# First sequence of a two-layer decoder: where its rotary tables are made and kept, and when its first inputs are loaded

## The chip, the cores and the metric

The kernel runs on the eight cores of one Trainium2 chip. Each core has five engines that run lists of instructions of their own: TensorE (PE, matrix products), VectorE (DVE), ScalarE (ACT), GpSimd (POOL) and SyncE (SP, which here only issues DMAs). They meet at semaphores. A core has 16 DMA engines; SyncE's issues go to one queue of them (q1, hardware_dynamic in the profile) and GpSimd's to another (q0, software_dynamic), and both queues share the 16. The metric is the device time of the slowest of the eight cores, in microseconds (us).

## What is computed

Sixteen sequences of 2048 tokens and width 1024 go through two layers; each core has two sequences. Layer 0 mixes with retention, layer 1 with forgetting attention; both attend to 256 memory tokens as well. What matters here is the beginning of layer 0:

```python
h = rmsnorm(x, g_pre_mix[i])
proj = h @ w_in_ret[j]
q, k, v, gate, mq = jnp.split(proj, [...], axis=-1)
q = rotary(q.reshape(B, S, RET_HEADS, RET_HEAD_DIM), positions)
k = rotary(k.reshape(B, S, RET_HEADS, RET_HEAD_DIM), positions)
...
kv = rmsnorm(mem, g_mem) @ w_mem_kv
```

`rmsnorm` multiplies by the reciprocal root of a row's mean square. `rotary` needs the cosine and sine of position times frequency, 64 frequencies for 2048 positions: these are the rotary tables.

## The kernel before

All activations lie transposed, feature on the partition and token along the row. A block is 512 tokens, so a sequence has four blocks of x, each 2 MB, and xT holds all of them in SBUF in float32.

The order of work is written by `make_plan`: it appends items to one list, `P.order`, and every engine's program walks that list and does its own part of each item. So the place of an item in the list is its place in the order of each engine. `P.take(ring, key, ...)` gives a tile out of a ring of tiles and notes which events must have emptied it; `P.open` and `P.weight` do the same for weight slots, whose loads GpSimd issues.

At the start, before: SyncE loads the positions, the constants `cst`, x's block 0, the constants `cin` (identity, mask and decay factors that VectorE casts to bf16, `const` in line 1467), x's block 1, the memory tokens `memT` in eight pieces, and x's blocks 2 and 3. VectorE then makes the tables in two groups of 19 steps (`rot`, line 1511; a group covers two blocks, one on each half of the partitions), and ScalarE takes three sines of each group in `rsin` (line 1282). The angle, scratch and result tiles of group 0 are the three scratch tiles F0 to F2 (the ring `FS`), those of group 1 lie in mixT. SyncE stores each group's three tables to DRAM (`rtab`, line 1815) and loads them back, 16 copies, onto the halves of the partitions that each block needs (line 1824): `cosT` and `sinT`.

The first norm of a block is: eight squares on ScalarE (`nsq`, line 1254) into tiles of `FS`, which TensorE sums over the partitions (`nss`, line 970), Ln and Exp on ScalarE (lines 1246 and 1248), and eight writes of the normalized block to hT on VectorE (`nout`, line 1489). A square waits for its tile, so the first three of block 0 wait until the tables of group 0 have been stored.

`retention` then runs 24 units (head, block), three in flight at different stages; while it runs unit j of the first four, it also does the norm of block j ahead of the unit's projections. For k and q a unit projects on TensorE (line 943), copies out on ScalarE (line 1354), swaps halves by two DMAs on SyncE (line 1833), multiplies by the cosine on GpSimd (line 1727) and by the sine and adds on VectorE (`rope`, lines 1553 and 1557). The gate of a unit (`gate`, lines 1293 to 1297) and its k tokens (line 1361), states (lines 1048, 1571) and v (line 1367) follow within the next unit. With unit 2 come the norm of the memory tokens and their keys and values (`mem_norm`, `mem_kv`, from the weight slots `MW0`). X0 and X1 are two more slots for head 0's gate and head 1's k. hT's second half (blocks 2 and 3) is not written before the norm of block 2.

## Time and profile before

| | us |
|---|---|
| median of three runs | 3768.17 (3765.19 to 3769.29) |
| the profiled execution, its own time | 3772.98 |
| its span on the slowest core (core 1) | 3771.4 |
| spans of the eight cores | 3745.6 to 3771.4 |
| TensorE busy | 3424.1 (91%) |
| ScalarE / VectorE / GpSimd busy | 1747.6 / 1478.2 / 820.4 |
| TensorE's mean granted clock, share of full speed | 0.970 to 0.976 |

The span is cut by the profile into 40 slices of about 94 us. TensorE is busy in nine tenths of nearly all of them; the first has two tenths. What fills the rest of that time the slices don't tell; the timeline shows it instruction by instruction and the DMA view by queue. Times in those views count from the first instruction of the core. A row of the DMA view gives, for the issues in a window, the median from issue to landing.

### The profile page before, as it was taken

The page shows a single profiled execution, that of the slowest core. Times are in us where ns is not written, and L with a number is a line of the kernel's source. Part 1 is how long each engine was busy: PE and PEld are TensorE (multiplying, and loading weights), DVE is VectorE, ACT ScalarE, POOL GpSimd, SP SyncE. Part 2 cuts the span into 40 slices and gives each one's busy share as a digit, 9 for nine tenths or more (in the row PEclk, how much of TensorE's full clock was granted, in tenths as well). Part 3 has the DMA queues.
Part 4 walks back from the last instruction along what each step waited for, and adds up shares of the span by engine and source line. Part 5 has one row for each costly group of instructions (what it writes and reads, how often), then busy time and mean ns, then how long its engine had stood idle before and what let it go on. Part 6 is the DMA issues. An engine that isn't in the chain of part 4 may idle for free.

```text
span 3771.4 us, 60111 instructions; the slowest of 8 cores (3745.6 to 3771.4 us)
## 1 busy us (share of the span) xinstructions
PE 3424.1 (91%) x19120; PEld 1652.8 (44%) x19120; DVE 1478.2 (39%) x2481; ACT 1747.6 (46%) x3212; POOL 820.4 (22%) x1077
## 2 busy tenths in 40 slices
PE   2898899999899999999949988999999998999996
PEld 1454344444444434444415543444444444444442
DVE  3665542432533345232146645314243332541412
ACT  2676632232788853222126765313237888431310
POOL 1364221212100022121125623212120000221211
PEclk9899999999999999999969999999999999999998
DMA  7344055554100204566464421555531001054654
GB/s 191 63 87 79 9 78 71 76 93 70 16 10 13 35 1 65 73 114 118 70 159 80 94 54 24 78 70 76 73 54 16 13 13 32 11 77 72 120 75 86
DMA packets 138797, 246.22 MB, mean 65 GB/s; under 512 B 19520, under 2 KB 21696, under 8 KB 138496
## 3 DMA queue, kind: packets, MB, share of 16 engines
q0 software_dynamic: 94176, 171.48, 32.0%
q1 hardware_dynamic: 44320, 70.89, 6.7%
q8 instruction: 168, 2.75, 0.3%
q14 instruction: 133, 1.09, 0.1%
HBM read 368.17 MB, written 19.92 MB: 103 GB/s over the span
## 4 chain that ended last, share of the span: by engine, by line
PE 77%; ACT 5%; DVE 5%; issue 5%; DMA 5%; SPq 2%; POOL 1%; DVEq 0%; ACTq 0%; POOLq 0%
PE pb L1177 23%; PE pb L1167 23%; PE pb L943 9%; PE pb L1154 5%; PE pb L1112 4%; PE pb L1129 4%; DMA mixT_s<-scrF 2%; PE pb L1102 2%; PE pb L1027 1%; ACT scrB L1305 1%; DMA wr_s<-wall 1%; PE pb L970 1%; ACT rl_s L1276 1%; DVE hT_s L1489 1%; DMA outT<-scrF 1%
## 5 line engine op out<-in xcount | busy, mean ns | idle before, releaser
L1167 PE MATMUL pb<-hT_s,wr_s 128*128 128x512 bf16 x4096 | 890.7, 380 | 7.8 <-DMA wr_s<-wall 7.6
L1707 POOL DMA_DIRECT2D wr_s<-wall x570 | 305.7, 536 | 1993.8 <-PE pb L1177 759.4
L1167 PEld LDWEIGHTS pb<-hT_s,wr_s 128*128 128x128 bf16 x4096 | 400.8, 98 | 495.0 <-issue 17.0
L1437 ACT ACTIVATE scrB<-pb 128x512 bf16<-128x512 f32 x512 | 304.8, 597 | 571.0 <-PE pb L1167 546.5
L1305 ACT ACTIVATE scrB<-pb 128x512 bf16<-128x512 f32 (+3 forms) x1024 | 485.8, 545 | 118.3 <-PE pb L1132 46.9
L1177 PE MATMUL pb<-mixT_s,wr_s 128*128 128x512 bf16 x2048 | 461.6, 379 | 1.7 <-DMA wr_s<-wall 1.7
L1177 PE MATMUL pb<-u2hi_s,wr_s 128*128 128x512 bf16 x2048 | 454.9, 379 | 0.7 <-DMA wr_s<-wall 0.7
L1443 ACT ACTIVATE scrB<-pb 128x512 bf16<-128x512 f32 x128 | 76.4, 597 | 778.3 <-DVE hT_s L1692 778.3
L1154 PE MATMUL pb<-scrB,u2hi_s 128*128 128x512 bf16 x960 | 335.2, 352 | 53.4 <-ACT scrB L1305 40.6
L1692 DVE CAST hT_s<-pb 128x512 bf16<-128x512 f32 x128 | 82.5, 686 | 728.2 <-PE pb L1177 728.2
L1177 PEld LDWEIGHTS pb<-mixT_s,wr_s 128*128 128x128 bf16 x2048 | 200.3, 98 | 243.8 <-issue 2.7
L1177 PEld LDWEIGHTS pb<-u2hi_s,wr_s 128*128 128x128 bf16 x2048 | 200.4, 98 | 242.5 <-issue 1.2
L943 PE MATMUL pb<-mixT_s,u2hi_s 128*128 128x512 bf16 x1024 | 245.6, 384 | 0.5 <-DVE mixT_s L1612 0.5
L943 PE MATMUL pb<-hT_s,wr_s 128*128 128x512 bf16 x832 | 213.1, 400 | 23.0 <-ACT scrF L1354 12.3
L1687 DVE TENSOR_TENSOR u2hi_s<-scrB 128x512 bf16<-128x512 bf16 x256 | 118.7, 466 | 278.9 <-ACT scrB L1437 278.8
L1129 PE MATMUL pb<-rsd,u2hi_s 68*128 68x512 bf16 (+3 forms) x640 | 220.4, 353 | 5.1 <-DVE small_s L1644 4.9
L1687 DVE TENSOR_TENSOR mixT_s<-scrB 128x512 bf16<-128x512 bf16 x256 | 142.9, 558 | 193.4 <-ACT scrB L1437 192.9
L1721 POOL TENSOR_TENSOR xT_s<-xT_s,scrF 128x512 f32<-128x512 f32 x112 | 139.5, 1266 | 332.7 <-DVE scrF L1501 332.7
L1677 DVE TENSOR_TENSOR mixT_s<-pb,rl_s 64x512 bf16<-64x512 f32 x128 | 88.2, 689 | 314.1 <-ACT rl_s L1279 313.9
L1489 DVE SCALAR_TENSOR_TENSOR hT_s<-xT_s,cst_s,rsd 128x512 bf16<-128x512 f32 x224 | 153.0, 746 | 92.4 <-ACT rsd L1248 92.4
L1501 DVE SCALAR_TENSOR_TENSOR scrF<-hT_s,cst_s,pb 128x512 f32<-128x512 bf16 x224 | 164.3, 742 | 52.5 <-DMA outT<-scrF 36.6
L1154 PEld LDWEIGHTS pb<-scrB,u2hi_s 128*128 128x128 bf16 x960 | 94.2, 98 | 185.8 <-issue 135.4
(189 smaller groups left out, 4087.6 us busy)
## 6 DMA issues: line engine op xcount, KB each, us to landing
wr_s<-wall POOLq DMA_DIRECT2D x570, 256.0 KB, 4.1
mixT_s<-scrF SPq DMA_DIRECT2D x192, 128.0 KB, 2.3
outT<-scrF SPq DMA_DIRECT2D x64, 256.0 KB, 4.0
u2hi_s<-wall POOLq DMA_DIRECT2D x62, 256.0 KB, 6.2
xT_s<-xT SPq DMA_DIRECT2D x4, 2048.0 KB, 24.0
xT_s<-xT SPq DMA_DIRECT2D x32, 256.0 KB, 5.6
mixT_s<-wall POOLq DMA_DIRECT2D x22, 256.0 KB, 8.6
u2hi_s<-rtab SPq DMA_DIRECT2D x32, 128.0 KB, 4.6
```

What stands on the lines that cost most here:

```text
L943: ins = pe.matmul(pb[:], lhsT=wu[:, k, :], rhs=src(k), start=k == 0, stop=k == NCH - 1)
L1112: ins = pe.matmul(bank[:], lhsT=wu[:, k, :], rhs=hT[:, k, bsl(b)], start=k == 0, stop=k == 7)
L1129: ins = pe.matmul(sc[:, 0:wd], lhsT=at("kx", s, p)[0:68, hh, tsl(kt)], rhs=qx(("qx", s, p, qb))[0:68, hh, BLK - wd:BLK], start=True, stop= ...
L1154: pe.matmul(ob[:, BLK - wd:BLK], lhsT=v, rhs=at("fp", s, i - AHEAD)[:, 0:wd], start=kt == 0, stop=fox_last(tile)).then_inc(*M.at("fpv", (s ...
L1167: ins = pe.matmul(pb[:], lhsT=wu[:, k, :], rhs=hT[:, k, bsl(b)], start=k == 0, stop=k == 7)
L1177: ins = pe.matmul(acc[b][:], lhsT=wu[:, k, :], rhs=u2T(f, b), start=f == 0, stop=f == 31)
L1305: act.activation(out=pt[:, 0:wd], in_=at("fs", s, i)[:, 0:wd], func=AF.Exp, scale=0.125).then_inc(*M.at("fex", (s, i)))
L1437: act.activation(out=r[:], in_=at("up", *k)[:], func=AF.Relu).then_inc(*M.at("relu", tuple(k)))
L1489: dve.scalar_tensor_tensor(out=hT[:, c, bsl(db)], in0=xT[:, c, bsl(b)], scalar=gcol(gi, l, c), in1=at("nrs", s, l, gi, b)[:], op0=ALU.mult ...
L1501: dve.scalar_tensor_tensor(out=t[:], in0=y, scalar=gcol(gi, l, oc), in1=rs, op0=ALU.mult, op1=ALU.mult).then_inc(*M.at("tst", (s, l, gi, b ...
L1687: dve.tensor_tensor(out=u2T(f, b), in0=r[:], in1=r[:], op=ALU.mult).then_inc(*M.at("u2", tuple(k)))
L1707: pool.dma_start(out=buf[slot], in_=wall_d[wall_idx[unit]]).then_inc(*M.at(f"w_{slot}", n, 16))
```

## The change

For the first sequence the tables are made in hT's second half (eight tiles HR0 to HR7) instead of in the scratch tiles. They are not stored to DRAM: SyncE copies them from there to `cosT` and `sinT`, as soon as the sines are done, and the writes of the norms of blocks 2 and 3 to that half wait for these copies. Group 0 is made ahead of the casts of `cin`; eight steps of group 1 come ahead of the first norm's writes, seven more behind the rotation of the first unit's q, the last four behind the writes of block 1's norm. That norm moves from the beginning of unit 1 to the end of unit 0. The sines of group 1 stand behind it, ahead of unit 0's gate. The squares of blocks 0 to 2 get the eight tiles of the ring `JS` in mixT. The ones that sum squares are set by a memset instead of a cast.

On SyncE `cst` is loaded in two parts, the second (masks and k's decay) behind `cin`, the positions of group 1 move behind x's block 0, and `memT` is one issue. X's blocks 2 and 3 move to GpSimd, behind the rotation of the first q, with the four memory weight tiles between them; X0 and X1 are loaded at the start. The second sequence and its tables are unchanged.

The diff without some hunks that only rename a semaphore for the split constants:

```diff
@@ -329,6 +329,8 @@
             ring = GB[l] if gi == 2 and b < 2 else FH if (s, l, gi, b) in normed else FS
+            if (s, l, gi) == (0, 0, 0) and b < 3:
+                ring = JS
             P.take(ring, ("nsq", s, l, gi, b, c), ("nss", (s, l, gi, b, c)))
@@ -411,11 +413,18 @@
         if i == 0:
-            P.take(PI, ("posi", s, g), ("rot", (s, g, "k2")))
-            ring = ("S0", "S1", "T0") if s == 0 and g == 1 else FS
+            P.take((f"HR{6 + g}",) if s == 0 else PI, ("posi", s, g), ("rot", (s, g, "k2")))
             for j, name in enumerate(("ang", "kf", "y0")):
-                P.take(ring, (name, s, g), (f"rtab{j}_{g}", s))
+                P.take((f"HR{3 * g + j}",) if s == 0 else FS, (name, s, g), (f"rtab{j}_{g}", s))
         P.add("rot", s, g, i)
+
+    def tables(g, first):
+
+        for i in range(first, len(ROT_STEPS)):
+            rot(0, g, i)
+        P.add("rsin", 0, g)
+        P.add("rtab", 0, 2 * g)
+        P.add("rtab", 0, 2 * g + 1)
 
@@ -502,6 +511,15 @@
                 P.add("rope", s, "q", h, b)
+            if s == 0 and j == 0:
+                P.add("load", 2)
+                P.open(MW0, ("mem0", 0), ("cbf", "all"))
+                P.add("load", 3)
+                for i in range(8, 15):
+                    rot(0, 1, i)
+                norm(s, l, 0, [1])
+                normed.add((s, l, 0, 1))
+                tables(1, 15)
 
@@ -723,30 +741,36 @@
     P.open(("W0", "W1", "W2"), "start")
+    P.open(("X0", "X1"), ("retention", 0))
+    P.add("pre",)
     P.add("pos", 0, 0)
+    P.add("const", "cst")
+    P.add("load", 0)
     P.add("pos", 0, 1)
-    P.add("const",)
-    for b in range(NBLK):
-        P.add("load", b)
-        if b == 0:
-            P.add("cin",)
-            P.open(MW0, ("mem0", 0), ("cbf", "ones"))
-        if b == 1:
-            P.add("memT", 0)
-    for g in range(2):
-        for i in range(len(ROT_STEPS)):
-            rot(0, g, i)
-        P.add("rsin", 0, g)
+    P.add("cin",)
+    P.add("const", "mask")
+    P.add("load", 1)
+    P.add("memT", 0)
+    for i in range(len(ROT_STEPS)):
+        rot(0, 0, i)
+    P.add("ccast",)
+    for i in range(8):
+        rot(0, 1, i)
+    norm(0, layers[0], 0, [0])
+    normed.add((0, layers[0], 0, 0))
+    P.add("rsin", 0, 0)
+    P.add("rtab", 0, 0)
+    P.add("rtab", 0, 1)
     for s in range(n_seq):
         for l in layers:
             if l % 2 == 0:
                 before = [("dn", (s - 1, layers[-1], 1, 7, 3))] if s else []
-                for b in range(NBLK):
-                    P.add("rtab", s, b)
                 if s:
+                    for b in range(NBLK):
+                        P.add("rtab", s, b)
                     P.add("memT", s)
                     P.open(MW0, ("mem0", s), *before)
-                P.open(("X0", "X1"), ("retention", s), *before)
+                    P.open(("X0", "X1"), ("retention", s), *before)
                 retention(s, l)
@@ -839,6 +863,8 @@
         buf["Z0"] = mix_flat[:, 11264:12288].bitcast(F32)
+        for i in range(8):
+            buf[f"HR{i}"] = hT[:, i, 1024:2048].bitcast(F32)
         buf["E0"] = u2hi[:, 7168:8192].bitcast(F32)
@@ -912,7 +938,7 @@
                 return xt_sem(3, b, c), (s, l - 1, 3, b, c)
-            return f"xin{b}", s
+            return f"xpool{b}" if s == 0 and b >= 2 else f"xin{b}", s
 
...
@@ -1464,18 +1491,24 @@
 
+            def before_all():
+                dve.memset(cbf[:, 0, :], 1.0).then_inc(*M.at("ones", 0))
+                dve.memset(mvaug[:].rearrange("p l a b c -> p (l a b c)"), 1.0).then_inc(*M.at("mvset", 0))
+
             def const():
                 w.wait_ge("cin", 0)
-                for i, off in enumerate((I_ONES, I_IDENT, I_NEG)):
-                    dve.tensor_copy(out=cbf[:, i, :], in_=cin_s[:, off:off + 128]).then_inc(*M.at("cbf", i))
+                for i, off in enumerate((I_IDENT, I_NEG)):
+                    dve.tensor_copy(out=cbf[:, 1 + i, :], in_=cin_s[:, off:off + 128]).then_inc(*M.at("cbf", i))
                 dve.tensor_copy(out=qdb[:].rearrange("p h m -> p (h m)"), in_=cin_s[:, I_QD:I_QD + 768]).then_inc(
-                    *M.at("cbf", "ones"))
-                dve.memset(mvaug[:].rearrange("p l a b c -> p (l a b c)"), 1.0).then_inc(*M.at("mvset", 0))
+                    *M.at("cbf", "all"))
 
             def nout(s, l, gi, b, c0):
                 db = b if gi == 0 else b % 2
                 w.wait_ge("nrs", (s, l, gi, b, "exp"))
                 before = prev_mlp(s, l)
+                if (s, l, gi) == (0, 0, 0) and b >= 2:
+                    for i in range(NBLK):
+                        w.wait_ge(f"rope{i}", 0)
                 for c in (c0, c0 + 1):
...
@@ -1710,6 +1746,11 @@
                         load_weights(n)
+                elif kind == "load" and k[0] >= 2:
+                    b, = k
+                    w.wait_ge("rsum", (0, "q", 0, 0))
+                    pool.dma_start(out=xT[:, :, bsl(b)], in_=xT_d[0][:, :, bsl(b)].rearrange("c p t -> p c t")).then_inc(
+                        *M.at(f"xpool{b}", 0, 16))
                 elif kind == "tail":
@@ -1779,10 +1820,11 @@
                 if kind == "const":
-                    sp.dma_start(out=cst[:], in_=cst_d).then_inc(*M.at("cst", 0, 16))
+                    part = slice(C_U, NCST) if k[0] == "cst" else slice(0, C_U)
+                    sp.dma_start(out=cst[:, part], in_=cst_d[:, part]).then_inc(*M.at(k[0], 0, 16))
                 elif kind == "cin":
                     sp.dma_start(out=cin_s, in_=cin_d).then_inc(*M.at("cin", 0, 16))
-                elif kind == "load":
+                elif kind == "load" and k[0] < 2:
                     b, = k
@@ -1798,9 +1840,7 @@
                         w.wait_ge("dn", (s - 1, layers[-1], 1, 7, 3))
-                    for c in range(NCH):
-                        ins = sp.dma_start(out=memT[:, c, :], in_=memT_d[s, c])
-                        ins.then_inc(*M.at("memT", s, 16))
+                    sp.dma_start(out=memT, in_=memT_d[s].rearrange("c p m -> p c m")).then_inc(*M.at("memT", s, 16))
                 elif kind == "pos" or kind == "rot" and k[0] > 0 and k[2] == 0:
@@ -1808,7 +1848,7 @@
                                      in_=pos_d[s:s + 1, bsl(2 * g + i)].broadcast_to([64, BLK])).then_inc(*M.at(f"pos{g}", s, 16))
-                elif kind == "rsin":
+                elif kind == "rsin" and k[0] > 0:
                     s, g = k
@@ -1818,10 +1858,14 @@
                     g, p0 = b // 2, 64 * (b % 2)
-                    for j in range(3):
-                        w.wait_ge(f"rtab{j}_{g}", s)
+                    for j, name in enumerate(("ang", "kf", "y0")):
+                        if s > 0:
+                            w.wait_ge(f"rtab{j}_{g}", s)
+                        else:
+                            w.wait_ge("sin", (s, g, (2, 0, 1)[j]))
+                    tables = [at(name, s, g) if s == 0 else rtab_d[s, g, j] for j, name in enumerate(("ang", "kf", "y0"))]
                     for q0, dst, j in ((0, cosT, 0), (64, cosT, 0), (0, sinT, 1), (64, sinT, 2)):
-                        ins = sp.dma_start(out=dst[q0:q0 + 64, bsl(b)], in_=rtab_d[s, g, j][p0:p0 + 64, :])
+                        ins = sp.dma_start(out=dst[q0:q0 + 64, bsl(b)], in_=tables[j][p0:p0 + 64, :])
                         ins.then_inc(*M.at(f"rope{b}", s, 16))
```

The first place is SyncE's list at the start, in which all loads of the queue and the tables' transfers stand. Before:

```order
L1809 DMA rl_s<-pos 64x512 x2
L1809 DMA rsd<-pos 64x512 x2
L1782 DMA cst_s<-cst 128x1124
L1787 DMA xT_s<-xT 128x8x512
L1784 DMA mixT_s<-cin 128x1152
L1787 DMA xT_s<-xT 128x8x512
L1802 DMA mixT_s<-memT 128x256 x8
L1787 DMA xT_s<-xT 128x8x512 x2
L1815 DMA rtab<-scrF 128x512 [waits sin]
L1815 DMA rtab<-scrF 128x512 x2
L1815 DMA rtab<-mixT_s 128x512 [waits sin]
L1815 DMA rtab<-mixT_s 128x512 x2
```

After:

```order
L1849 DMA hT_s<-pos 64x512 x2
L1824 DMA cst_s<-cst 128x350
L1829 DMA xT_s<-xT 128x8x512
L1849 DMA hT_s<-pos 64x512 x2
L1826 DMA mixT_s<-cin 128x1152
L1824 DMA cst_s<-cst 128x774
L1829 DMA xT_s<-xT 128x8x512
L1843 DMA mixT_s<-memT 128x8x256
L1868 DMA u2hi_s<-hT_s 64x512 [waits sin]
L1868 DMA u2hi_s<-hT_s 64x512 x7
L1877 DMA mixT_s<-scrF 64x512 [waits raw]
```

The stores to rtab and x's blocks 2 and 3 are gone from it, the part of cst, the positions of group 1 and memT stand elsewhere, and the copies for blocks 0 and 1 (u2hi from hT) stand behind memT.

The second place is VectorE from the end of the tables to the second norm, where L1489 (before) and L1522 (after) are the first norm's writes, L1553 and L1557 (L1586 and L1590) the rotation. Before:

```order
L1546 TENSOR_TENSOR mixT_s<-mixT_s 128x512 [waits rot]
L1544 TENSOR_SCALAR mixT_s<-mixT_s 128x512 [waits rot]
L1489 SCALAR_TENSOR_TENSOR hT_s<-xT_s,cst_s,rsd 128x512 [waits nrs,xin0]
L1489 SCALAR_TENSOR_TENSOR hT_s<-xT_s,cst_s,rsd 128x512 x7
L1553 TENSOR_TENSOR mixT_s<-mixT_s,u2hi_s 128x512 [waits rope0,S0]
L1557 TENSOR_TENSOR u2hi_s<-mixT_s 128x512 [waits rt2,rt1]
L1553 TENSOR_TENSOR mixT_s<-mixT_s,u2hi_s 128x512 [waits S1]
L1557 TENSOR_TENSOR mixT_s<-mixT_s 128x512 [waits rt2,rt1]
```

After:

```order
L1568 SCALAR_TENSOR_TENSOR hT_s<-hT_s 128x512 [waits rot] x2
L1571 TENSOR_SCALAR hT_s<-hT_s 128x512 [waits rot]
L1522 SCALAR_TENSOR_TENSOR hT_s<-xT_s,cst_s,rsd 128x512 [waits nrs,xin0]
L1522 SCALAR_TENSOR_TENSOR hT_s<-xT_s,cst_s,rsd 128x512 x7
L1586 TENSOR_TENSOR mixT_s<-mixT_s,u2hi_s 128x512 [waits rope0,S0]
L1590 TENSOR_TENSOR u2hi_s<-mixT_s 128x512 [waits rt2,rt1]
L1586 TENSOR_TENSOR mixT_s<-mixT_s,u2hi_s 128x512 [waits S1]
L1590 TENSOR_TENSOR mixT_s<-mixT_s 128x512 [waits rt2,rt1]
L1573 TENSOR_SCALAR hT_s<-hT_s 128x512 [waits rot]
L1579 TENSOR_TENSOR hT_s<-hT_s 128x512 [waits rot]
```

Of group 1 only eight steps stand ahead of the first writes now; its next steps follow the first rotation, ahead of block 1's writes.

The third place is ScalarE from the copies of the first k and q to the second unit's k; L1254 (L1281) are the squares, L1246 and L1248 (L1273 and L1275) Ln and Exp, L1293 to L1297 (L1320 to L1324) the gate. Before:

```order
L1354 ACTIVATE scrF<-pb 128x512 [waits pk]
L1354 ACTIVATE scrF<-pb 128x512 [waits pq]
L1367 ACTIVATE u2hi_s<-pb 128x512 [waits pv]
L1254 ACTIVATE scrF<-xT_s 128x512 [waits xin1]
L1254 ACTIVATE scrF<-xT_s 128x512 [waits rt1,S0]
L1254 ACTIVATE scrF<-xT_s 128x512 [waits rt1,S1]
L1254 ACTIVATE scrF<-xT_s 128x512 [waits nss] x5
L1246 ACTIVATE rsd<-pb,cst_s 128x512 [waits nss]
L1248 ACTIVATE rsd<-rsd 128x512 [waits nrs]
L1293 ACTIVATE u2hi_s<-pb 128x512 [waits pg]
L1295 ACTIVATE u2hi_s<-u2hi_s,cst_s 128x512 [waits e1]
L1297 ACTIVATE u2hi_s<-u2hi_s 128x512 [waits e1]
```

After:

```order
L1394 ACTIVATE u2hi_s<-pb 128x512 [waits pv]
L1281 ACTIVATE mixT_s<-xT_s 128x512 [waits xin1]
L1281 ACTIVATE mixT_s<-xT_s 128x512 x7
L1273 ACTIVATE rsd<-pb,cst_s 128x512 [waits nss]
L1275 ACTIVATE rsd<-rsd 128x512 [waits nrs]
L1311 ACTIVATE hT_s<-hT_s 128x512 [waits rot]
L1313 ACTIVATE hT_s<-hT_s 128x512 [waits sin]
L1314 ACTIVATE hT_s<-hT_s 128x512
L1320 ACTIVATE u2hi_s<-pb 128x512 [waits pg]
L1322 ACTIVATE u2hi_s<-u2hi_s,cst_s 128x512 [waits e1]
L1324 ACTIVATE u2hi_s<-u2hi_s 128x512 [waits e1]
L1381 ACTIVATE scrF<-pb 128x512 [waits pk]
```

The sines of group 1 (L1311 to L1314) stand between block 1's norm and the gate, and the squares wait for x alone.

## Rows read from the trace of the kernel before

**Rows 1.** Chain that ended last, 0 to 60 us: start, length, what.

```profile
25.31 15.32 SPq L1787
...
40.75 17.25 DMA rtab<-scrF
```

**Rows 2.** Timeline, 0 to 60 us, SyncE's issues: start, length, queue, line, op.

```profile
3.58 0.84 SPq L1782 DMA_DIRECT2D cst_s<-cst  x1
4.46 0.79 SPq L1787 DMA_DIRECT2D xT_s<-xT  x1
5.29 3.45 SPq L1784 DMA_DIRECT2D mixT_s<-cin  x1
8.78 2.12 SPq L1787 DMA_DIRECT2D xT_s<-xT  x1
10.94 13.79 SPq L1802 DMA_DIRECT2D mixT_s<-memT  x8
```

**Rows 3.** DMA issues in short windows: count, KB, median us to landing.

```profile
xT_s<-xT SPq DMA_DIRECT2D x1, 2048.0 KB, 16.6
cst_s<-cst SPq DMA_DIRECT2D x1, 562.0 KB, 11.1
...
xT_s<-xT SPq DMA_DIRECT2D x1, 2048.0 KB, 20.6
mixT_s<-cin SPq DMA_DIRECT2D x1, 576.0 KB, 17.9
...
mixT_s<-memT SPq DMA_DIRECT2D x1, 128.0 KB, 21.0
...
xT_s<-xT SPq DMA_DIRECT2D x1, 2048.0 KB, 32.0
```

**Rows 4.** DMA queues in 0:10, 10:24, 24:45: packets, MB, share of engines' time.

```profile
q0 software_dynamic: 331, 0.61, 54.6%
...
q1 hardware_dynamic: 1805, 4.18, 91.8%
...
q1 hardware_dynamic: 2364, 3.50, 57.0%
```

**Rows 5.** Timeline, VectorE: constants, second table group, first norm's writes.

```profile
23.67 0.55 DVE L1471 CAST qdb_s<-mixT_s 128x768 bf16<-128x768 f32 x1
...
37.27 0.42 DVE L1525 CAST mixT_s<-rsd 128x512 f32<-128x512 int32 x1
...
48.89 0.43 DVE L1544 TENSOR_SCALAR mixT_s<-mixT_s 128x512 f32<-128x512 f32 x1
...
66.28 5.39 DVE L1489 SCALAR_TENSOR_TENSOR hT_s<-xT_s,cst_s,rsd 128x512 bf16<-128x512 f32 x8 [16.96 <-ACT rsd L1248]
```

**Rows 6.** Timeline, ScalarE: table loads and the first norm's squares.

```profile
37.43 1.28 ACT L1284 ACT_TABLE_LOAD   x1 [37.43 <-DVE scrF L1544]
...
58.07 2.43 ACT L1254 ACTIVATE scrF<-xT_s 128x512 bf16<-128x512 f32 x4 [6.79 <-DMA rtab<-scrF]
...
63.40 1.28 ACT L1246 ACT_TABLE_LOAD   x1 [0.81 <-PE pb L970]
```

**Rows 7.** Timeline, end of unit 0 to the squares of block 2.

```profile
80.22 0.69 DVE L1557 TENSOR_TENSOR mixT_s<-mixT_s 128x512 f32<-128x512 f32 x1 [0.17 <-DVE mixT_s L1553]
...
84.50 0.58 ACT L1293 ACTIVATE u2hi_s<-pb 128x512 f32<-128x512 f32 x1
84.77 5.39 DVE L1489 SCALAR_TENSOR_TENSOR hT_s<-xT_s,cst_s,rsd 128x512 bf16<-128x512 f32 x8 [3.85 <-ACT rsd L1248]
...
85.99 0.63 ACT L1297 ACTIVATE u2hi_s<-u2hi_s 128x512 f32<-128x512 f32 x1
...
90.98 0.60 ACT L1354 ACTIVATE scrF<-pb 128x512 f32<-128x512 f32 x1 [4.37 <-PE pb L943]
...
93.84 0.39 PE L1048 MATMUL pb<-u2hi_s 128*128 128x128 bf16 x4
...
97.30 4.25 ACT L1254 ACTIVATE scrF<-xT_s 128x512 bf16<-128x512 f32 x8
```

More of the change, by code:

```diff
@@ L1015, in kt @@
                 tp = spot("kt", s, h, b)
+                w.wait_ge("cbf", "all")
                 w.wait_ge("rsum", (s, "k", h, b))
@@ L1587, in dve_program @@
             for kind, *k in P.order:
-                if kind == "cin":
+                if kind == "pre":
+                    before_all()
+                elif kind == "ccast":
                     const()
```

7 lines of the change are left out of this document (4 added, 3 removed).

## The prediction

> **What bounds the kernel now.** I went to the start of the trace, since the change touches nothing behind the first retention units, and read it in four views: the chain of work that ended last, the DMA issues with their time to landing, the DMA queues' shares, and the timeline. The chain of the first 60 us holds no compute: it runs along SyncE's DMA issues and ends in a store of a rotary table to DRAM, issued at 40.75 and taking 17.25 us [rows 1], so to 58.0. It is that slow because the same queue still carries x: its last block is issued at 25.31 [rows 1] and lands 32.0 us later, at 57.3 [rows 3]. The first norm's squares wait for that store, because they use the three scratch tiles in which the tables were made: they start at 58.07 [rows 6], though x's first block was there at 21.1 (issued at 4.46, 16.6 us to landing) [rows 2, 3]. The first normalized tile is written at 66.28 [rows 5]. TensorE can project nothing before that. So in this stage each us by which that write moves is a us of the end, until another wait stands later.
>
> The queues decide what can be early. While x streams alone, SyncE's queue moves 4.18 MB in 91.8% of 14 us: 325 GB/s. Weights, which are cast on the way, move 0.61 MB in 54.6% of 10 us: 112 GB/s of written bytes [rows 4]. The 16 DMA engines are shared, so a weight byte costs three times an x byte.
>
> **Part 1: the first norm no longer waits for the stored tables.** The squares of blocks 0 to 2 get tiles of their own and the tables live in hT's second half. What is late next is VectorE, which must now do the first table group (19 steps), three casts of the constants in cin, and eight steps of the second group ahead of the first write. The casts wait for cin. Before, cin is issued at 5.29 and takes 17.9 us, 23.2 [rows 2, 3]. After, 387 KB of cst stand behind it instead of ahead: 0.40 MB at 325 GB/s, 1.2 us less. But the two weight tiles X0 and X1 (0.52 MB) are now loaded at the start: at 112 GB/s 4.7 us more of the same engines. So cin lands at 23.2 - 1.2 + 4.7 = 26.7. The first table group is not later: cst landed at 3.58 + 11.1 = 14.7 [rows 2, 3] even whole, and the 19 steps of a group take 12.05, 0.634 each with the gaps (second group, 37.27 to 48.89 + 0.43 [rows 5]), so it ends at 26.75 at the latest, as cin lands. The casts ran from cin's landing, 23.2, to 23.67 + 0.55 = 24.2 [rows 5]: 1.0, with one more of them. Eight steps are 8 x 0.634 = 5.1. The first write is thus at 26.7 + 1.0 + 5.1 = 32.8. ScalarE's side just hides under it: x's first block lands at 21.1 - 2.0 (0.66 MB less ahead of it) + at most 4.7 = 23.8, and squares to first write took 58.07 to 66.28, 8.2 [rows 5, 6]: 32.0 at the latest. Gain up to here: 66.28 - 32.8 = **33.5 us**. The upper end is 4.7 more, if the early weights take no turn from cin; a lower one is in the rivals.
>
> **Part 2: tables copied from SBUF, behind x and the memory tokens.** The store to DRAM and its reload go. The eight copies for blocks 0 and 1 are issued when the first sines are done, but stand on SyncE's queue behind x's second block (8.78 + 20.6 + 4.7 = 34.1) and memT, 1.05 MB; with memT in it that queue moved 3.50 MB in 57.0% of 21 us, 292 GB/s [rows 2 to 4], so 3.6 us: 37.7. Four copies are 0.52 MB more: 40 to 41. The first rotation on GpSimd would want them about 39.6, and VectorE takes its result some 3 us later, so I put this at nothing. If memT took as long as its last piece did before (issued in the 13.79 us from 10.94, 21.0 to landing: 45 [rows 2, 3]), the second norm would be 3.5 late.
>
> **Part 3: three more table loads on ScalarE.** A load stands ahead of the sines at 37.43 and of the Ln at 63.40, 1.28 us each [rows 6]: they are in different sets. Before, all sines come ahead of all norms. After, one group comes between the first norm and the second, and the other between the second norm and the gate, which makes three loads more. The first of them is the second norm's Ln: its first write is at 84.77 [rows 7] - 33.5 + 1.3 = 52.5. VectorE would be ready just before: the rotation ends at 80.22 + 0.69 - 33.5 = 47.4 [rows 7], and seven table steps at 0.634 make 51.8. Gain left: 32.2.
>
> **Part 4: the second group's sines stand ahead of the first gate.** On ScalarE they are placed before the gate's exponentials, the copies of the next k and q, and the k tokens; they wait for the last four table steps, which VectorE does after the eight writes. 52.5 + 5.4 for the writes [rows 7] + 4 x 0.634 = 60.4; load and three sines 3.2 (from 37.43 to just ahead of the store that they release at 40.75 [rows 1, 6]): 63.6; the load back 1.3; gate 2.1 (84.50 to 85.99 + 0.63 [rows 7]): 67.0; two evictions like that at 90.98, 1.2 with the gap: 68.2; and from the state matmuls to the squares of block 2 93.84 to 97.30, 3.5 [rows 7]: 71.7. Before, write to squares took 97.30 - 84.77 = 12.5; now 19.2. TensorE finishes the two projections in that time and then waits. Cost: **6.7**, gain left 97.30 - 71.7 = **25.6 us**. Nobody behind gives it back: from there ScalarE, VectorE and TensorE run the same list. If TensorE's work hides part of it (the projections took some of the 12.5 before), the cost could be 0.
>
> The Trainium skill weighs against this part: "ScalarE: Activation LUTs", What ACT_TABLE_LOAD costs, counts about 2.66 us for every switch, a drain included. The trace doesn't agree: from the load's start at 37.43 to the store behind the third sine at 40.75 there are 3.3 us, which three sines and 2.66 would overfill. By the page, three more switches on the path would cost 4.1 more, and the time would be 3746.7.
>
> **Part 5: x's blocks 2 and 3 and the first memory weights on GpSimd's queue.** They are issued once the first q is rotated, at 47.4 plus GpSimd's own three steps, about 49. Alone on the engines block 2 takes 2.1 MB / 325 GB/s = 6.5 us, to 56; four weight tiles at 112 GB/s 9.4, to 66; block 3 to 72. Block 2 is wanted at 71.7, block 3 and the weights later still. So nothing is lost at that rate. No row shows an x load issued by GpSimd; the other bound is the longest landing of an x block on SyncE, 32.0 us [rows 3]: 81, or 9.6 us late. I take the first, since that 32.0 stood behind another block and weights. GpSimd has nothing to do before the second unit's k is out at 67.6, so its issuing costs nothing; SyncE's copies of the second unit share engines with block 3 meanwhile; VectorE's next norm, at about 78, leaves them room.
>
> The rest (memT in one issue, the ones by memset, cst in two parts) is off the path. Sequence 2 keeps its order, and every ring of tiles comes out at the same turn.
>
> **Sum.** 33.5 - 1.3 - 6.7 = 25.6 us. The profiled execution took 3772.98 with a span of 3771.4; this gives 3747.4 for it. It lies 4.8 above the median of the three runs, 3768.17, and the difference carries over: **3742.5 us**.
>
> **Rivals.**
> - Late loads: block 2 lands after 32 us, and the first table copies late with memT. For it speaks that all cores load at once; against it, that the queues are empty by then. 9.6 + 3.5 back: 3755.6. Chance 0.16.
> - The sines cost nothing on the path, or the early weights do not hold up cin: 6.7 or 4.7 more, 3736 to 3738, both 3731. Against it: ScalarE's list is strictly in order. Chance 0.16.
> - The change does not do what it says: the first norm still waits for traffic, or block 2 takes about 48 us from its issue, and the gain is a new wait of the same length: 3768. Chance 0.04.
> - Slower: block 2's 1024 rows are issued by GpSimd and land so slowly that the squares of block 2 come later than before. The point is a landing 48 us after issue (49 + 48 = 97, as against 97.30 [rows 7]), one and a half times the longest in the trace; at 60 us the third norm is 12 late: 3780. Chance 0.04.
>
> **How the numbers follow.** The forecast has 0.60. The range goes from both gains of the second rival, 3731, to the late loads of the first, 3757. About 0.2% (7.5 us) is what a measurement of this kernel can tell from no change. Forecast and the first two rivals are faster by more: 0.92; within it 0.04; slower 0.04.
>
> **What would show it.** Right: first write of hT near 33 us; no store to rtab in the first 100 us; two table loads by the sines and one by the gate's exponential between 52 and 68; squares of block 2 near 72 with the engine waiting for VectorE before, not for a DMA. Wrong: squares of block 2 released by the x load on GpSimd's queue; the first rotation released by the copies from hT; cin's casts well off 26.7; or cores whose start is 25 us earlier and whose end is not.

## The result, and the profile of the changed kernel

The changed kernel is faster: the ratio of its time to that of the kernel before is 0.9948, with a 95% interval from 0.9936 to 0.9959. That is 19.6 us of 3768 (15.4 to 24.1); the forecast was 25.6. The median of its five executions is 3747.3 us (3746.3 to 3756.0); the forecast was 3742.5, and its range reached from 3731 to 3757. A second comparison, in a later set of runs, gave 0.9937 (0.9921 to 0.9952), 23.7 us.

In some executions the four cores of one die, or of both, run at a lower granted clock and take longer; all times here leave those dies and executions out.

The time is that of the slowest of eight cores, which is not always the same one and scatters by several us. For effects of a few us I use the mean span of the cores as well, die by die: 3760.1 us before (65 dies, standard error 0.5) and 3738.8 after (19 dies, 0.7). The change takes 21.3 us from it.

The start of the slowest core after, in the order of the forecast. ScalarE's timeline (start, length, engine, line, operation; in brackets the idle time ahead and what ended it), which answers to [rows 6, 7]:

```profile
24.63 4.27 ACT L1281 ACTIVATE mixT_s<-xT_s 128x512 bf16<-128x512 f32 x8
...
31.15 1.28 ACT L1311 ACT_TABLE_LOAD   x1
32.45 0.63 ACT L1311 ACTIVATE hT_s<-hT_s 128x512 f32<-128x512 f32 x1
...
47.14 1.28 ACT L1273 ACT_TABLE_LOAD   x1 [0.60 <-PE pb L996]
48.44 0.69 ACT L1273 ACTIVATE rsd<-pb,cst_s 128x512 f32<-128x512 f32 x1
...
58.27 1.28 ACT L1311 ACT_TABLE_LOAD   x1 [8.43 <-DVE hT_s L1577]
...
60.83 0.61 ACT L1314 ACTIVATE hT_s<-hT_s 128x512 f32<-128x512 f32 x1
61.46 1.28 ACT L1320 ACT_TABLE_LOAD   x1
62.75 0.60 ACT L1320 ACTIVATE u2hi_s<-pb 128x512 f32<-128x512 f32 x1
```

The squares of block 0 start at 24.63, no longer at 58.07 behind a store of tables. The sines' loads stand at 31.15 and 58.27, the second norm's logarithm at 47.14, the gate's exponential at 61.46. Ahead of 58.27 ScalarE waits 8.43 us for VectorE's last table step: that is the place of the second group's sines in its list.

VectorE's timeline, which answers to [rows 5, 7]:

```profile
25.72 0.36 DVE L1501 CAST cbf_s<-mixT_s 128x128 bf16<-128x128 f32 x2 [2.09 <-DMA mixT_s<-cin]
...
31.53 5.38 DVE L1522 SCALAR_TENSOR_TENSOR hT_s<-xT_s,cst_s,rsd 128x512 bf16<-128x512 f32 x8
42.45 0.69 DVE L1586 TENSOR_TENSOR mixT_s<-mixT_s,u2hi_s 128x512 f32<-128x512 f32 x1 [5.54 <-DMA mixT_s<-scrF]
...
50.35 5.38 DVE L1522 SCALAR_TENSOR_TENSOR hT_s<-xT_s,cst_s,rsd 128x512 bf16<-128x512 f32 x8
...
67.18 1.08 DVE L1604 SCALAR_TENSOR_TENSOR small_s<-small_s,pb 128x128 f32<-128x128 f32 x3
77.42 0.69 DVE L1586 TENSOR_TENSOR mixT_s<-mixT_s,u2hi_s 128x512 f32<-128x512 f32 x1 [9.16 <-DMA mixT_s<-scrF]
...
80.36 6.28 DVE L1522 SCALAR_TENSOR_TENSOR hT_s<-xT_s,cst_s,rsd 128x512 bf16<-128x512 f32 x8
```

The three rows at L1522 are the first writes of the norms of blocks 0, 1 and 2. The row to stop at is 77.42: here VectorE waits 9.16 us for the swap copies of the second unit (`mixT_s<-scrF`), and the third norm's writes stand behind that rotation in its list. The kernel before has no such wait; there the rotation follows the states at once, and the writes wait for ScalarE's factors:

```profile
96.11 0.69 DVE L1553 TENSOR_TENSOR mixT_s<-mixT_s,u2hi_s 128x512 f32<-128x512 f32 x1
...
103.81 5.39 DVE L1489 SCALAR_TENSOR_TENSOR hT_s<-xT_s,cst_s,rsd 128x512 bf16<-128x512 f32 x8 [4.69 <-ACT rsd L1248]
```

The DMA view of the changed kernel says why; first the swaps of unit 0 (39 to 42 us), then each queue's share of the engines' time and the swaps of unit 1 (66 to 68), then x's blocks 2 and 3 on GpSimd's queue (count, KB each, us from issue to landing):

```profile
mixT_s<-scrF SPq DMA_DIRECT2D x4, 128.0 KB, 2.3
...
q0 software_dynamic: 122, 0.50, 72.5%
q1 hardware_dynamic: 104, 0.18, 27.6%
...
mixT_s<-scrF SPq DMA_DIRECT2D x2, 128.0 KB, 9.8
...
xT_s<-xT POOLq DMA_DIRECT2D x1, 2048.0 KB, 12.6
...
xT_s<-xT POOLq DMA_DIRECT2D x1, 2048.0 KB, 25.8
```

The same copy lands in 2.3 us while SyncE's queue alone moves data, and in 9.8 us while block 3, issued at 50.66 and landed at 76.5, streams on the other queue. The Trainium skill has the rule ("DMA: Bandwidth & Descriptors", Issuing engines are not separate DMA queues): transfers started by SyncE and by GpSimd run on the same 16 engines and interleave. The trace agrees (72.5 and 27.6% of the engines' time from 66 to 68 us), and gives the price.

### The profile page after: what moved, and what is told of

Its sections match the earlier page's. It is cut to its first block, busy times and chain, and to the rows that moved or that the text cites. A ratio compares the mean times of both kernels' runs of the same rounds, so it can differ in the third digit from the quotient of the medians.

```text
span 3747.2 us, 60073 instructions; the slowest of 8 cores (3727.7 to 3747.2 us)
## 1 busy us (share of the span) xinstructions
PE 3430.7 (92%) x19120; PEld 1656.3 (44%) x19120; DVE 1478.5 (39%) x2481; ACT 1750.5 (47%) x3215; POOL 823.2 (22%) x1079
## 4 chain that ended last, share of the span: by engine, by line
PE 77%; DVE 6%; DMA 5%; ACT 5%; issue 5%; POOL 1%; SPq 1%; DVEq 0%; ACTq 0%; POOLq 0%
PE pb L1204 23%; PE pb L1194 23%; PE pb L969 9%; PE pb L1181 5%; PE pb L1139 4%; PE pb L1156 4%; DMA mixT_s<-scrF 2%; PE pb L1129 2%; ACT scrB L1332 1%; PE pb L1054 1%; DMA wr_s<-wall 1%; DVE hT_s L1522 1%; PE pb L996 1%; ACT rl_s L1303 1%; DMA outT<-scrF 1%
## 5 line engine op out<-in xcount | busy, mean ns | idle before, releaser
L1522 DVE SCALAR_TENSOR_TENSOR hT_s<-xT_s,cst_s,rsd 128x512 bf16<-128x512 f32 x224 | 153.8, 750 | 66.2 <-ACT rsd L1275 66.2
```

Source lines behind the costliest of these rows:

```text
L1522: dve.scalar_tensor_tensor(out=hT[:, c, bsl(db)], in0=xT[:, c, bsl(b)], scalar=gcol(gi, l, c), in1=at("nrs", s, l, gi, b)[:], op0=ALU.mult ...
```

## The experiments

Their results in one table. The third norm's gain is its first write in the kernel before (102.5) minus that in the kernel named, both as means over the cores of one profile; the end's gain is 3760.1 minus the mean span, with its standard error. Where two runs are of one kernel, the write is the second's and the spans are pooled.

| kernel | second norm's first write | third norm's first write | third norm's gain | end's gain |
|---|---|---|---|---|
| changed kernel | 50.5 | 79.8 | 22.7 | 21.3 ± 0.9 |
| squares_only (cores 4 to 7, in both kernels) | 76.9 | 96.1 | 6.6 | 4.9 ± 2.3 |
| x_on_sync | 63.2 | 90.2 | 12.3 | 11.3 ± 1.1 |
| xw_late, xw_late_b | 49.4 | 79.3 | 23.2 | 22.6 ± 1.2 |
| x3_late | 50.5 | 77.5 | 25.1 | 22.8 ± 1.5 |
| sines_early | 57.5 | 77.2 | 25.3 | 25.3 ± 1.1 |
| sines2 | 53.3 | 73.4 | 29.1 | 28.6 ± 1.6 |
| x3_sines2, x3_sines2_b | 53.4 | 73.2 | 29.3 | 28.9 ± 1.0 |
| norm1_first | 41.8 | 74.3 | 28.2 | 28.6 ± 1.4 |
| norm1_x2 | 41.5 | 73.5 | 29.0 | 27.5 ± 1.1 |

The last two columns agree within 2.3 us in every row, whatever was moved. The second norm's write foretells less: in sines_early it comes 7 us later than in the changed kernel, and the end 4 us sooner.

**One part alone: squares_only.**

```diff
+            if (s, l, gi) == (0, 0, 0) and b < 3:
+                ring = JS
             P.take(ring, ("nsq", s, l, gi, b, c), ("nss", (s, l, gi, b, c)))
```

> The kernel before with one part of the change alone: the first norms' squares of blocks 0 to 2 get tiles of their own; the order, the loads and the stored tables stay as before. Theory A (after the store, the next late thing is ScalarE's order, in which all six sines stand ahead of the squares and end at 51.3): the squares start at about 51.3 instead of 58.07, the first write is at about 59.5 instead of 66.28, and the rotation still finds its tables (reload issued at 59.3, landing near 62.5); 6.8 us earlier throughout, about 3760 against 3767. Theory B (the store of the tables was the only wait, and the tiles alone bring most of the change): first write near 49, about 17 us earlier, 3750. Theory C (tables by DRAM are the next wait and nothing comes of it): the first write is earlier but the rotation is released by the reload as late as before, 3767.

ScalarE's timeline on core 6:

```profile
50.17 0.61 ACT L1289 ACTIVATE mixT_s<-mixT_s 128x512 f32<-128x512 f32 x1
50.69 4.25 ACT L1256 ACTIVATE mixT_s<-xT_s 128x512 bf16<-128x512 f32 x8
```

Theory A. The squares follow the sixth sine without a gap. Tiles of their own buy 6.6 us at the third norm; the rest comes of the change's other parts together.

**One part undone: x_on_sync.**

```diff
     P.add("memT", 0)
+    P.add("load", 2)
+    P.add("load", 3)
...
-                elif kind == "load" and k[0] < 2:
+                elif kind == "load":
```

> The changed kernel with one part undone: x's blocks 2 and 3 are loaded on SyncE's queue right behind the memory tokens, as a queue in order, and not by GpSimd behind the first rotation. Theory A (the queue is served in order, and the copies of the tables stand behind 4.18 MB more at 325 GB/s, 12.9 us): the copies land near 52 instead of 38, the first rotation starts near 52 instead of 38.75, the second norm's first write comes at 62 to 65 instead of 50.5, and 9 to 14 us of the gain go: about 3750 on the mean span. Theory B (the copies are interleaved with x's packets or the engines are free enough): the first rotation less than 4 us later and under 4 us lost.

GpSimd's timeline on the slowest core of that run:

```profile
53.21 2.48 POOL L1763 TENSOR_TENSOR mixT_s<-scrF,u2hi_s 128x512 f32<-128x512 f32 x2 [48.84 <-DMA u2hi_s<-hT_s]
```

Theory A: the first rotation waits for the table copies until 53, not 38.75, and half of the change's gain is gone. Where x's later blocks are queued is worth 10 us.

**The early weights: xw_late and xw_late_b.**

```diff
-    P.open(("X0", "X1"), ("retention", 0))
+    P.open(("X0", "X1"), ("retention", 0), ("cbf", 0))
```

> The changed kernel with the two weight tiles X0 and X1 loaded only when the constants have been cast (about 25), and not at the start. Theory A (the forecast's price for them: they take 4.7 us of the DMA engines from cin): cin lands at 21 to 22 instead of 25.7 and x's block 0 at about 21 instead of 23.3; the first write then follows VectorE's steps alone, at 29.5 to 30 instead of 31.53. Theory B (the weights take no turn from cin): cin and block 0 land within 0.7 us of where they did, and the first write stays within 0.5 us of 31.5. In both, the two tiles now share the engines with x's block 1 and the memory tokens, so the copies of the first tables may land up to 4 us later; the end moves by less than 3 us either way (3744 to 3750).

> The run xw_late once more, for a second trace of its first 60 us. Theory A (the two early weight tiles take turns from cin, and what a later load of them gives is taken back by the next wait, the copies of the tables): cin lands near 21 to 23 instead of 25.7, the first write is at 28 to 29.5 instead of 31.1 (mean of the cores), GpSimd's first rotation is still released by the table copies at 37 to 39, VectorE waits about 8 us for it instead of 5.5, and the second norm's first write is less than 1.5 us earlier than 50.5. Theory B (the 2.5 us at the first write were the run's own): first write back at 30.5 to 31.5.

cin's landing, the changed kernel first and then this one:

```profile
mixT_s<-cin SPq DMA_DIRECT2D x1, 576.0 KB, 16.8
...
mixT_s<-cin SPq DMA_DIRECT2D x1, 576.0 KB, 14.2
```

Two lines of VectorE in the second run:

```profile
28.37 5.38 DVE L1522 SCALAR_TENSOR_TENSOR hT_s<-xT_s,cst_s,rsd 128x512 bf16<-128x512 f32 x8
41.12 0.69 DVE L1586 TENSOR_TENSOR mixT_s<-mixT_s,u2hi_s 128x512 f32<-128x512 f32 x1 [7.37 <-DMA mixT_s<-scrF]
```

Theory A of the second run in both halves; the first run's 4.7 us, the forecast's price, was too much. The weights do take turns from cin, 2.6 us, and the first write comes 2.6 us sooner (mean 28.5 for 31.1). But the first rotation does not (first at 40.2 to 42.5 on the eight cores, 40.8 to 42.8 in the changed kernel): on six cores the table copies release it (on seven in the changed kernel), and VectorE waits 2 us longer.

**The swaps beside block 3: x3_late.**

```diff
                 P.add("load", 2)
                 P.open(MW0, ("mem0", 0), ("cbf", "all"))
-                P.add("load", 3)
...
+            if s == 0 and j == 1:
+                P.add("load", 3)
...
-                    w.wait_ge("rsum", (0, "q", 0, 0))
+                    w.wait_ge("rsum", (0, "q", 0, b - 2))
```

> The changed kernel with one move: the load of x's block 3 stands behind the rotation of the second unit's q on GpSimd's queue instead of right behind block 2 and the memory weights. Theory A (the part of the gain that is missing at the third norm went into unit 1's swap copies, which share the DMA engines with x's block 3): the swaps of unit 1, issued near 67, land in 2.3 to 5 us instead of 9.3 to 9.8; the rotated q is done near 76 and the third norm's first write comes near 77 instead of 80.4 (mean over the cores 76.5 instead of 79.8); block 3 lands before its squares at about 99, so that the fourth norm is earlier by the same 3 to 4 us, and the end comes at about 3744 against 3747.3. Theory B (the third norm is late for another reason, VectorE's own list or the norm's chain through TensorE): the swaps land sooner and the third norm's first write moves by less than 1 us; the time stays at 3747. Theory C (the load only moves the collision on): the third norm is 3 to 4 us earlier, but block 3 or the swaps of unit 2 are late by as much, and the fourth norm does not move.

The swaps of unit 1, and VectorE:

```profile
mixT_s<-scrF SPq DMA_DIRECT2D x4, 128.0 KB, 2.8
```

```profile
70.42 0.69 DVE L1587 TENSOR_TENSOR mixT_s<-mixT_s,u2hi_s 128x512 f32<-128x512 f32 x1 [2.60 <-DMA mixT_s<-scrF]
...
76.58 5.39 DVE L1523 SCALAR_TENSOR_TENSOR hT_s<-xT_s,cst_s,rsd 128x512 bf16<-128x512 f32 x8 [3.14 <-ACT rsd L1276]
```

Theory A at this place: the rotation is done 3 us before the norm's factors, which now set the write, 2.4 us sooner in the mean. From the squares to the write it takes 6.7 us on each of the eight cores, 7.4 to 11.9 in the changed kernel. TensorE's granted clock is no rival here: from 50 to 75 us it is 0.69 in this run and 0.68 in the changed kernel, on the slowest core of each. At the fourth norm 1.9 of the 2.4 us is left, and at the end 1.5 ± 1.5. That the collision delays the third norm is shown; that it costs the end its 2.4 us is not shown by this run alone.

**The place of the second sines: sines_early and sines2.** In both, eight of the second group's remaining steps stand behind the first norm's writes, and three behind the first rotation. In the first, the sines stand behind two of block 1's squares; in the second, behind all eight:

```diff
-                for i in range(8, 15):
+                for i in range(16, len(ROT_STEPS)):
                     rot(0, 1, i)
-                norm(s, l, 0, [1])
+                for kind, *k in sorted(norm_groups(s, l, 0, 1), key=lambda g: ("sq", "ss", "out").index(g[0])):
+                    if kind == "ss" and k[-1] == 0:
+                        P.add("rsin", 0, 1)
+                    norm_do(kind, *k)
                 normed.add((s, l, 0, 1))
-                tables(1, 15)
+                P.add("rtab", 0, 2)
+                P.add("rtab", 0, 3)
...
+    for i in range(8, 16):
+        rot(0, 1, i)
```

> The changed kernel with the second table group moved: eight of its remaining steps behind the first norm's writes, where VectorE waits 5.5 us for the first swaps, the last three behind the first rotation, and its sines on ScalarE between the squares and the logarithm of block 1, with the sine table still loaded (two table loads fewer). Theory A (the forecast's: the sines ahead of the gate hold the path by about 6.7 us): the second norm's first write moves from 50.35 to about 52.4, since sines and steps stand ahead of it; the gate, the copies of k and q and the squares of block 2 no longer wait for the last table steps; the squares of block 2 come at 64.5 to 66 instead of 70.4. The swaps of unit 1 then start near 61, still beside the weights and block 3, so the third norm's first write comes at 74 to 77 instead of 80.4, and the end at about 3742 to 3745. Theory B (the sines are hidden behind TensorE's projections and cost nothing): the squares of block 2 stay within 1 us of 70.4 or come later by the 2 us of the second norm, and the time stays at 3747 to 3749. Theory C (collision on the DMA engines sets this stage): the squares of block 2 are 4 to 6 us earlier, but the third norm's first write stays within 1.5 us of 80.4, released by the swaps.

> As the run sines_early, with its slip mended: there the sines of the second table group stood behind the first two of block 1's eight squares, so the other six waited for VectorE's last table step and the second norm's first write came at 57.5 (mean of the cores) and not at 52.4; from that write to the squares of block 2 it took 12.4 us, as in the kernel before. Here all eight squares come first, then the sines, then the logarithm. Theory A (the sines ahead of the gate cost 6.7 to 7.5 us on the path): the second norm's first write at 52 to 53, the squares of block 2 some 12.5 us behind it, at 64.5 to 66 instead of 70.4, released by nothing but the list; the third norm's first write, with the swaps of unit 1 beside the weights and block 3, at 72 to 77 instead of 79.8. Theory B (the sines are hidden): squares of block 2 within 1 us of 70.4. On the mean span of the cores A gives 3 to 7 us less than the changed kernel's 3739.

ScalarE in sines2:

```profile
42.96 4.25 ACT L1287 ACTIVATE mixT_s<-xT_s 128x512 bf16<-128x512 f32 x8
48.86 0.63 ACT L1317 ACTIVATE hT_s<-hT_s 128x512 f32<-128x512 f32 x1 [1.65 <-DVE hT_s L1583]
...
50.74 1.28 ACT L1279 ACT_TABLE_LOAD   x1
...
53.35 0.58 ACT L1326 ACTIVATE u2hi_s<-pb 128x512 f32<-128x512 f32 x1
...
65.86 4.25 ACT L1287 ACTIVATE mixT_s<-xT_s 128x512 bf16<-128x512 f32 x8
```

From the second norm's first write to the squares of block 2 it takes 20.3 us in the changed kernel (means 50.45 and 70.70), 12.7 in sines2 (53.3 and 66.0) and 12.5 in the kernel before (83.5 and 96.0). So the sines' place costs 7.6 to 7.8 us there: theory A, a little more than the 6.7 forecast. sines_early shows it from the other side: its second norm is 7 us later than the changed kernel's, and its squares of block 2 come no later (70.5 for 70.7). It met none of its theories whole: the second norm was expected at 52.4 and came at 57.5, the squares stayed as theory B has it, and the end is 4.0 ± 1.3 us sooner, as theory A has it. Its swaps, issued from 64.8 on and landing in 6.9 us, no longer hold up the third norm: from squares to write it takes 6.7 to 7.0 us on all cores. Together with x3_late, which takes the same wait away by other means, the end is 3.1 ± 1.1 us sooner than in the changed kernel; so the 2.6 us lost at the third norm most likely do reach the end.

**Both: x3_sines2.** The diffs are those of x3_late and sines2.

> The runs x3_late and sines2 in one: block 3's load behind unit 1's rotation, and the second group's sines between block 1's squares and its logarithm. If the two costs (sines ahead of the gate, swaps beside block 3) are independent: squares of block 2 at 64.5 to 66, the third norm's first write 6.5 us behind them, at 71 to 72.5 instead of 79.8 (x3_late alone 77.5), and the mean span some 6 to 8 us under the changed kernel's 3739. If they are one wait, seen twice: not better than the better of the two, 77.

> The run x3_sines2 once more for its time, which rested on few executions. From its trace (third norm's first write at 73.1, as sines2 alone has 73.4): 3730 to 3732 on the mean span of the cores, the slowest core near 3742, 0.9925 to 0.994 of the kernel before, which is 5 to 7 us under the changed kernel. If block 3's load beside the swaps costs something behind the third norm after all, it is 2 us or more under sines2 (3731.5).

The two are not independent: 73.2 at the third norm against 73.4 for sines2 alone, and 28.9 against 28.6 at the end. From squares to write it takes 9.1 us in the changed kernel (70.7 to 79.8), 6.5 in the kernel before (96.0 to 102.5) and 7.4 in sines2 (66.0 to 73.4): with the sines out of the way the swaps are issued sooner, from 60.5 on and not from 66.75, and though they still land in 9.2 us, less than 1 us of their wait is left. x3_sines2 is at 0.9917 of the kernel before (0.9901 to 0.9932; sines2 alone 0.9931, 0.9909 to 0.9953), and 7.6 ± 1.1 us under the changed kernel on the mean span (3731.2 against 3738.8), a little more than expected. No kernel of the study is faster, but sines2 and norm1_first can't be told from it.

**A different order: norm1_first and norm1_x2.** Block 1's norm stands right behind block 0's; in the second, block 2's load is back behind the first rotation.

```diff
...
+    for i in range(8, 15):
+        rot(0, 1, i)
+    norm(0, layers[0], 0, [1])
+    normed.add((0, layers[0], 0, 1))
...
```

> The changed kernel in another order, to see how much the first stage still holds: block 1's whole norm stands right behind block 0's, ahead of the first rotation; seven of the second group's steps lie between the two norms' writes, the last four behind the first rotation; its sines stand on ScalarE behind the copy of unit 1's q; block 2 of x is issued by GpSimd as soon as the first table copies have landed, and the memory weights and block 3 behind unit 1's rotation. If TensorE waits for VectorE and ScalarE in this stage and for nothing else: the second norm's first write at 41 to 43 instead of 50.5, the first rotation 3 to 5 us later than before, squares of block 2 at 58 to 64, the third norm's first write at 66 to 70 instead of 79.8, and 8 to 12 us less at the end, 3727 to 3731 on the mean span against 3739. Rival (something else is behind it, such as the table copies of the second group, which must be out of hT before the third norm may write there, or swaps beside block 2): the third norm's first write at 74 or later and under 5 us less at the end.

> The run norm1_first with x's block 2 issued behind the first rotation again, as in the changed kernel, so that the first swaps don't share the engines with it. In norm1_first the first swaps of unit 0 landed 10 us after issue and the first rotation came at 53.6; TensorE waited there for the k tokens, which stand ahead of the next q in its list; and the third norm's writes waited for the copies of the second tables out of hT. If the shared engines were the cause of both: the first rotation at 46 to 50, TensorE's wait for the k tokens 1 to 3 us instead of 4.8, the sines of the second group from about 56 instead of 61, the copies out of hT by 66, the third norm's first write at 67 to 70 instead of 74.3, and the mean span at 3725 to 3728 instead of 3731.5. If block 2, now landing near 60, or VectorE's list is the bound: third norm's first write at 72 or later and no gain over sines2 (3731.5).

For norm1_x2 the rival held: third norm's first write at 73.5, and no gain over sines2 (3732.6). For norm1_first it held at the third norm (74.3) but not at the end, which is 7.3 ± 1.5 us sooner than the changed kernel's, where the rival had under 5 and the other theory 8 to 12. In norm1_first VectorE's third norm, in norm1_x2 ScalarE's squares of block 2:

```profile
75.81 5.39 DVE L1528 SCALAR_TENSOR_TENSOR hT_s<-xT_s,cst_s,rsd 128x512 bf16<-128x512 f32 x8 [9.00 <-DMA u2hi_s<-hT_s]
```

```profile
66.63 4.27 ACT L1287 ACTIVATE mixT_s<-xT_s 128x512 bf16<-128x512 f32 x8 [3.65 <-DMA xT_s<-xT]
```

The second norm is 9 us earlier than in the changed kernel, and the third comes no sooner than in sines2: in the one it waits for the second tables' copies out of hT, in the other for block 2, issued only at 54.20 behind the first rotation.

**The changed kernel again: after_again.**

> The changed kernel once more, unaltered, for its later course. In its first profile the mean gain of the eight cores over the kernel before is 25 us from 400 to 1650 us and 21 at the end; 2 us go at the start of the second sequence and 2 near 3200 to 3300. Theory A (the loss belongs to the change, which brings the cores to those two stages in another position): the same loss of 3 to 5 us between 1650 and 3500 shows again. Theory B (it is spread from execution to execution): the gain at the end lies within 2 us of that at 1650, about 24 to 26.

On the first profile the mean gain of the cores falls from 25.0 at 1650 us to 21.0 at the end; on this one it is 22.7 at 1650 and 23.1 at the end. (Gain is read at the same ScalarE instruction, counted from the end of the list.) So the late loss is not the change's: theory B, though at 23.1 the gain lies under the 24 to 26 expected. In both profiles the gain rises again behind the third norm, from 22.6 and 21.7 us at 150 us to 25.4 and 23.4 at 400: one profile's gain at one point is no better than 1 to 2 us.

## Why the prediction was right or wrong

**What bounds the start: right.** The first norm waited for the stored tables and the queue that carried them; with that gone the first write moved by 34.8 us (66.28 to 31.53; 34.1 in the mean of the cores; forecast 33.5).

**Part 1: right, one term too large.** cin was cast at 25.72, forecast 26.7. The early weights cost cin 2.6 us (xw_late_b), not 4.7. The second rival's gain from it, 4.7 at the end, did not come: of those 2.6 us 0.6 are left at the third norm, since the next wait, the table copies, takes the rest.

**Part 2: right, without a margin.** The copies released the first rotation at 38.75, on the slowest core 0.4 us behind the copied k (38.34). The prediction had this release among its signs of being wrong; it cost too little to be one. Its own landing, 40 to 41, was a slip: 37.7 and 0.52 MB at its 292 GB/s make 39.5. xw_late_b shows that this wait is next; x_on_sync, that behind two blocks of x it would have cost 10.

**Part 3: too cautious.** The second norm was written at 50.35, forecast 52.5. ScalarE had it ready at 49.85 in spite of its table load; the write followed VectorE's seven steps, and the rotation ahead of them ended at 45.48, not 47.4. The load is 1.28 us, and the next activation starts 0.02 us behind it (47.14 and 48.44); at 61.46 a load itself starts 0.02 us behind the sine ahead of it (60.83 + 0.61). The Trainium skill's 2.66 us a switch ("ScalarE: Activation LUTs", What ACT_TABLE_LOAD costs) is again not what the trace shows. That the time the prediction gave by it, 3746.7, lies so near the measured 3747.3 is chance.

**Part 4: right, 1 us too small.** The sines, with the table steps that they wait for, stand ahead of the gate and cost 7.6 to 7.8 us, forecast 6.7; sines2 takes them away and 7.3 ± 1.7 us of the end with them. Squares of block 2: 70.38, forecast 71.7; the gain there was 25.3 in the mean of the cores, forecast 25.6. That these agree so closely is partly luck: the second norm gained 33.1 instead of 32.2, and the sines took as much more.

**Part 5: here it failed.** "VectorE's next norm, at about 78, leaves them room", I wrote of the swaps of unit 1. I gave the loads of block 2, the weights and block 3 their rates, and put the swaps' cost at nothing, as if small copies on the other queue landed in their usual time. They took 9.8 us instead of 2.3; block 2 landed at 60.2 (forecast 56), which no engine waited for, and block 3 at 76.5 (72). So the sum ended one wait too early: "Nobody behind gives it back" was claimed from the squares of block 2 on, and the gain fell from 25.3 there to 22.7 at the third norm's write. x3_late, with block 3 out of the swaps' way, has 25.1. These 2.6 us are of the size to be most of the 4.3 that are missing from the end's 21.3. (The late case in this part is off by a little too: 81 lies 9.3 behind 71.7, not 9.6.)

**The carry-over: unfounded, though the gain doesn't hang on it.** I took the profiled execution's 4.8 us above the median as something that would stay. On the mean span that execution was typical (3759.9, over all executions 3760.1); only its slowest core was far out. After the change the two profiled executions, 3748.7 and 3743.0, lie 1.4 above and 6.0 below the median of their sets. Up to the squares of block 2 the sum made on the slowest core's trace held for the cores' mean; which core is slowest at the end, and by how much, scatters by several us and can't be worked out from one trace.

**The rivals.** Late loads did not come (block 2 landed 12.6 us after issue, not 32), nor did the slower case; the sines were not free. The forecast's order of events held, with one wait too few. Of its signs of being wrong one more came in part: cores whose start is 25 us earlier and whose end is 21.

**What stays open.** Of the 4.3 us, 2.6 are the swaps by the trace at the third norm. How much of that the end keeps is known only roughly: taking the swaps' wait away brought 1.5 ± 1.5 us there in x3_late, 4.0 ± 1.3 in sines_early, whose order differs in more than that. The other 1.7 are within what the runs can tell.

## What to carry to other kernels

Give each small copy that a compute engine waits for a landing time beside the loads that you move next to it, not its landing time alone: here 9.8 us for 2.3. Follow a gain to the first point behind which all engines run the same list with the same waits (here the third norm) and price every edit there, since what is won ahead of it can be taken by the next wait. On several cores, forecast their mean, and set the slowest core's scatter apart.

## What the runs showed of the hardware

VectorE and GpSimd hold each other up. In norm1_x2, on the slowest core, VectorE's eight writes and one of its steps stand beside GpSimd's additions:

```profile
41.72 7.42 DVE L1528 SCALAR_TENSOR_TENSOR hT_s<-xT_s,cst_s,rsd 128x512 bf16<-128x512 f32 x8 [1.32 <-ACT rsd L1281]
...
54.91 3.06 DVE L1583 TENSOR_SCALAR hT_s<-hT_s 128x512 f32<-128x512 f32 x1
```

```profile
42.19 3.10 POOL L1774 TENSOR_TENSOR mixT_s<-scrF,u2hi_s 128x512 f32<-128x512 f32 x2 [37.83 <-ACT scrF L1387]
...
55.18 2.49 POOL L1774 TENSOR_TENSOR mixT_s<-scrF,u2hi_s 128x512 f32<-128x512 f32 x2
```

The writes take 5.38 us in the changed kernel and 7.42 here: two of them take 1.76 and 1.75 us, the others 0.75. The step takes 0.43 there and 3.06 here, until GpSimd's second operation is over at 57.7. The Trainium skill tells it as a lock on a shared port pair, which whichever instruction starts first holds to its end ("SBUF — State Buffer", SBUF: two separate sides). The rows agree that one engine waits out whole instructions of the other. They don't show who goes first: the step is recorded as starting 0.27 us ahead of the first addition, and yet waits for both.

TensorE's granted clock in the first stage, by windows (length; busy us and count of PE, PEld (weight loads), DVE, ACT and POOL; then PEclk, the granted clock as a share of full speed, the DMA engines' share and GB/s), the kernel before and then the changed one, each on its slowest core:

```profile
50.00:75.00 25.00, 11.64 (x23) 2.83 (x24) 5.39 (x8) 8.88 (x15) 1.26 (x1) 1.00 0.69 211
75.00:100.00 25.00, 19.95 (x123) 9.23 (x121) 13.91 (x22) 14.11 (x26) 6.78 (x7) 0.86 0.16 37
100.00:125.00 25.00, 19.05 (x133) 10.79 (x134) 15.07 (x34) 14.09 (x32) 5.16 (x7) 0.73 0.27 42
```

```profile
25.00:50.00 25.00, 17.47 (x72) 5.95 (x72) 16.62 (x29) 16.82 (x28) 7.68 (x9) 0.98 0.64 188
50.00:75.00 25.00, 16.43 (x77) 7.91 (x77) 10.32 (x19) 13.22 (x21) 4.10 (x5) 0.68 1.00 254
75.00:100.00 25.00, 15.20 (x102) 8.55 (x102) 17.44 (x35) 10.85 (x26) 5.13 (x7) 0.66 0.22 41
100.00:125.00 25.00, 19.42 (x119) 9.06 (x117) 14.02 (x26) 14.40 (x25) 7.32 (x7) 0.73 0.35 76
```

The changed kernel's TensorE is busy in 17.5 of the 25 us from 25 on, and then has more than half of 50 to 100 us at the lower of its two levels (1.2 GHz; means of 0.68 and 0.66), where before it had 1.00 and 0.86. What that costs was not tried apart. It is not what made the third norm late, since x3_late has 0.69 and 0.73 there.
